# Another order of steps in the context job's mLSTM and attention pass, and a wait for state stores at the program's end

## The diff under test

For job P, outputs O move to the head of a pass; e2 and hma come into its first half; in the second half U and e4 come ahead of S, kw and W, the value step comes behind all of these, and the transposes of a finished tile (hm) behind the value step. Job S keeps its order. The states of P get a place in memory that the tail doesn't overwrite, and the wait for their stores moves from the end of the mix to the end of the program; the small store of m has a signal of its own and is still waited for at the mix's end.

```diff
@@ -143,7 +143,7 @@
     o_lat = [signal("o_lat%d" % i, 16) for i in range(2)]
     l_wq, l_wkv, l_cs, l_rep = signal("l_wq", 16), signal("l_wkv", 16), signal("l_cs", 16), signal("l_rep", 16)
     l_st = [signal("l_st%d" % i, 16) for i in range(2)]
-    o_st = signal("o_st", 16)
+    o_st, o_m1 = signal("o_st", 16), signal("o_m1", 16)
     l_wo = signal("l_wo", 16)
     o_gate = signal("o_gate", 16)
     l_gbc = [signal("l_gbc%d" % i, 16) for i in range(2)]
@@ -270,7 +270,13 @@
             J.chains = [(d, s, [2 * s + d, 2 * s + 1 - d], [True] * 2) for s in range(4) for d in range(2)]
             turns = list(range(8)) * 2
         NCH = len(J.chains)
-        J.Cst = two("Cst", [128, 4, 129], F32, NCH)
+        if isS:
+            J.Cst = two("Cst", [128, 4, 129], F32, NCH)
+        else:
+            below = B.at
+            B.at = B.end // 64 * 64 - 16384 - NCH * 2112
+            J.Cst = two("Cst", [128, 4, 129], F32, NCH)
+            states_at, B.at = B.at - NCH * 2080, below
         J.MX = N("MX", [128, 128], BF16)
         J.ML = N("ML", [64, 128], BF16)
         J.GX = N("GX", [128, 128], BF16)
@@ -349,7 +355,7 @@
             J.wo = N("wo", [128, 8, 1024], BF16)
         else:
             J.wo = N("wo", [128, 8, 1024], BF16, True)
-            assert B.at <= B.end - 16384
+            assert B.at <= states_at
 
 
         J.row_of = {}
@@ -415,7 +421,7 @@
         J.xmid = N("xmid", [128, 8, 1024], F32)
         J.rl = two("rl", [128, 512], BF16)
         J.ssc = two("ssc", [128, 4], F32)
-        assert B.at <= B.end - (8 * 2736 * 2 if isS else 16384)
+        assert B.at <= (B.end - 8 * 2736 * 2 if isS else states_at)
         B.at = keep + 16384
         J.xnc = two("xnc", [128, 1024], BF16, 8)
         assert B.at <= tail
@@ -557,30 +563,35 @@
             else:
                 ahead = J.full_of[p + 1] if p + 1 < 16 else None
                 if i == 0:
+                    yield "O", x
+                    if x.last:
+                        yield "e1", x
                     if p:
                         yield "inv", p - 1
+                    if z is not None:
+                        yield "e2", z
                     if ahead is not None:
                         if ahead.first:
                             yield "kT", ahead
                         yield "D", ahead
-                    yield "O", x
-                    if x.last:
-                        yield "e1", x
                     if z is not None:
-                        yield "e2", z
                         yield "e3", z
+                    if p:
+                        yield "hma", p - 1
                 else:
+                    yield "U", x
+                    if z is not None:
+                        yield "e4", z
                     if ahead is not None:
                         yield "S", ahead
                         yield "kw", ahead
-                    yield "U", x
-                    if p:
-                        yield "hma", p - 1
-                    if ahead is not None and ahead.state:
-                        yield "W", ahead
-                    if z is not None:
-                        yield "e4", z
-                        yield "hm", z
+                        if ahead.state:
+                            yield "W", ahead
+
+        def after(p, i):
+            z = J.full_of[p - 1] if p else None
+            if i and not J.isS and z is not None and z.last:
+                yield "hm", z
 
         x = J.full_of[0]
         for m in range(J.LA):
@@ -596,11 +607,12 @@
             p, i = divmod(n, J.K)
             if n + J.LA < 16 * J.K:
                 yield "st", n + J.LA
-            if i == 0:
+            if i == 0 or not J.isS:
                 yield from beside(p, i)
             yield "pv", n
-            if i:
+            if i and J.isS:
                 yield from beside(p, i)
+            yield from after(p, i)
             if i == J.K - 1:
                 yield "ev", p
         z = J.full_of[15]
@@ -1873,12 +1885,12 @@
             return
         for d in range(2):
             m = J.mb[0:1, 48 * (1 - d) + 32:48 * (1 - d) + 48].rearrange("o (s h) -> o s h", s=4)
-            sp.dma_start(out=o_m[:, d, :].unsqueeze(0), in_=m).then_inc(*o_st("m", d))
+            sp.dma_start(out=o_m[:, d, :].unsqueeze(0), in_=m).then_inc(*o_m1(d))
         for ci, (d, si, tiles, full) in enumerate(J.chains):
             q.wait_ge(*ml_dve.of(j, "C", J.last_of[ci]))
             sp.dma_start(out=o_C[si, d].rearrange("h k v -> k h v"), in_=J.Cst[ci][:, :, 0:128]).then_inc(*o_st(ci, "C"))
             sp.dma_start(out=o_n[si, d].rearrange("h k -> k h"), in_=J.Cst[ci][:, :, 128], allow_slow_non_contiguous=True).then_inc(*o_st(ci, "n"))
-        q.wait_ge(*o_st.of(len(J.chains) - 1, "n"))
+        q.wait_ge(*o_m1.of(1))
 
     def sync_tail(q, J):
         sp, j = nc.sync, J.s
@@ -1891,6 +1903,8 @@
         for ti in range(8):
             q.wait_ge(*up_pool.of(j, "xmid", 3, ti))
             sp.dma_start(out=J.yout[ti * 128:(ti + 1) * 128, :], in_=J.xmid[:, ti, :]).then_inc(*o_y(j, ti))
+        if not J.isS:
+            q.wait_ge(*o_st.of(len(J.chains) - 1, "n"))
         q.wait_ge(*o_y.of(J.s, 7))
 
     def up_before(qq, g, fb, n):
```

## What the kernel has to compute

```python
def step(carry, inp):                       # mLSTM, one chunk, one direction
    C, n, m = carry
    ...
    s = einsum('bhtk,bhsk->bhts', qc, kc) * w_intra
    num = einsum('bhts,bhsv->bhtv', s, vc) + w_inter[..., None] * einsum('bhtk,bhkv->bhtv', qc, C)
    den = sum(s, -1) + w_inter * einsum('bhtk,bhk->bht', qc, n)
    h = num / maximum(abs(den), exp(-m_t))[..., None]
    C_new = decay[..., None, None] * C + einsum('bhs,bhsk,bhsv->bhkv', w, kc, vc)
    ...
# both directions are summed, normed per head and gated by sigmoid(mo)
hm = rmsnorm(h_f + flip(h_b), mlstm_norm_g) * sigmoid(mo)
ha = softmax(q @ k.T * scale) @ v           # 8 heads
x = x + g1 * (concat([hm, ha], -1) @ w_out)
x = x + g2 * (square(relu(norm(x) @ w_mlp_up)) @ w_mlp_down)
# outputs: both groups' tokens, the context's ckv and k_rope, and its final states C, n, m of both directions
```

## The kernel as it stood

| | us |
|---|---|
| Median of 3 runs | 1447.67 |
| Lowest and highest | 1441.74, 1476.14 |
| The profiled execution's own time | 1444.37 |
| Its span on the slowest core | 1442.5 |
| Spans of all 8 cores | 1436.8 to 1442.5 |
| PE busy (share of the span) | 1124.3 (78%) |
| DVE busy | 592.0 (41%) |
| ACT busy | 598.2 (41%) |
| POOL busy | 387.4 (27%) |

### Profiler output for the unedited kernel

One profiled execution on the slowest core, in us unless ns is written; L12 is line 12 of the kernel. 1 busy time (PEld: TensorE's weight loads), 2 busy tenths in 40 slices (PEclk: granted clock), 3 DMA queues, 4 the chain that ended last, 5 costly groups with the idle time before them and its releaser, 6 DMA issues.

```text
span 1442.5 us, 19298 instructions; the slowest of 8 cores (1436.8 to 1442.5 us)
## 1 busy us (share of the span) xinstructions
PE 1124.3 (78%) x6186; PEld 544.6 (38%) x6289; DVE 592.0 (41%) x1095; ACT 598.2 (41%) x1232; POOL 387.4 (27%) x332
## 2 busy tenths in 40 slices
PE   0268875567999887999999917876786658999998
PEld 0124432333443333444444413433443324444443
DVE  0112332665554553643333322227476536333332
ACT  2034543557999996321121114456564323112111
POOL 1201101112221442523433410121033234343243
PEclk9879998788999998999999958988687569999999
DMA  9960101662000300974373861012002259661602
GB/s 160 175 122 22 60 30 34 112 105 43 2 1 1 59 1 28 232 121 57 60 117 50 192 167 34 13 33 56 1 1 23 23 106 196 92 96 34 106 23 95
DMA packets 62181, 103.97 MB, mean 72 GB/s; under 512 B 12452, under 2 KB 32708, under 8 KB 62084
## 3 DMA queue, kind: packets, MB, share of 16 engines
q0 software_dynamic: 35680, 64.02, 28.4%
q1 hardware_dynamic: 26404, 38.72, 9.9%
HBM read 153.55 MB, written 11.70 MB: 115 GB/s over the span
## 4 chain that ended last, share of the span: by engine, by line
PE 63%; DVE 11%; DMA 10%; ACT 7%; issue 6%; POOL 2%; DVEq 1%; POOLq 0%; SPq 0%; ACTq 0%
PE pbig_p L983 15%; PE psm_p L972 15%; PE pbig_p L682 5%; PE pst_s L841 5%; PE ppo_s L849 3%; DMA wi_S<-w_in 3%; PE pbig_p L696 3%; DMA waba_S<-w_ada 2%; PE pbig_p L951 2%; PE pbig_p L688 2%; PE psm_p L672 2%; DMA xt_P<-xp 1%; DMA xmid_S<-xs 1%; DMA o_n<-Cst_P 1%; ACT Eb_S L1146 1%
## 5 line engine op out<-in xcount | busy, mean ns | idle before, releaser
L1146 ACT ACTIVATE Eb_S<-pst_s,ssk_S 128x512 bf16<-128x512 f32 x288 | 172.5, 718 | 12.2 <-PE pst_s L841 11.9
L841 PE MATMUL pst_s<-QT_S,KT_S 96*128 96x512 bf16 x288 | 110.4, 385 | 6.6 <-ACT Eb_S L1146 3.4
L983 PE MATMUL pbig_p<-wd_P,ub_P 128*128 128x512 bf16 x501 | 111.6, 379 | 0.6
L983 PE MATMUL pbig_p<-wd_S,ub_S 128*128 128x512 bf16 x501 | 111.6, 379 | 0.6
L972 PE MATMUL psm_p<-h2T_S,wu_S 128*128 128x512 bf16 x502 | 111.3, 379 | 0.5
L972 PE MATMUL psm_p<-h2T_P,wu_P 128*128 128x512 bf16 x502 | 111.3, 379 | 0.5
L1781 POOL TENSOR_TENSOR xmid_P<-xmid_P,tmp_P 128x1024 f32<-128x1024 f32 x32 | 75.0, 2345 | 131.7 <-DVE tmp_P L1628 131.7
L1207 ACT ACTIVATE rl_P<-psm_p 128x512 bf16<-128x512 f32 x64 | 38.2, 597 | 171.9 <-PE psm_p L972 170.5
L1207 ACT ACTIVATE rl_S<-psm_p 128x512 bf16<-128x512 f32 x64 | 38.2, 597 | 171.6 <-PE psm_p L972 170.1
L1781 POOL TENSOR_TENSOR xmid_S<-xmid_S,tmp_S 128x1024 f32<-128x1024 f32 x32 | 75.0, 2345 | 127.4 <-DVE tmp_S L1628 127.4
L849 PE MATMUL ppo_s<-Eb_S,V_S 128*128 128x512 bf16 x266 | 100.9, 381 | 8.4 <-DVE poc_S L1486 8.3
(11 more groups left out here) (422 smaller groups left out, 1986.3 us busy)
## 6 DMA issues: line engine op xcount, KB each, us to landing
xt_S<-xs SPq DMA_DIRECT2D x16, 512.0 KB, 4.8
wabb_S<-w_ada POOLq DMA_DIRECT2D x8, 1024.0 KB, 8.4
wu_S<-w_up POOLq DMA_DIRECT2D x4, 2048.0 KB, 18.9
wd_S<-w_dn POOLq DMA_DIRECT2D x4, 2048.0 KB, 29.1
wu_P<-w_up POOLq DMA_DIRECT2D x4, 2048.0 KB, 20.3
wd_P<-w_dn POOLq DMA_DIRECT2D x4, 2048.0 KB, 29.0
wi_S<-w_in POOLq DMA_DIRECT2D x8, 684.0 KB, 30.5
wi_P<-w_in POOLq DMA_DIRECT2D x8, 684.0 KB, 23.7
```

The costliest lines, as they stand in the source:

```text
L841: mm = pe.matmul(ps[:, col:col + w], lhsT=J.KT[0:96, h, kt * 128:(kt + 1) * 128], rhs=J.QT[0:96, h, q0:q0 + w], start=True, stop=True)
L983: mm = pe.matmul(pb[:, nb * 512:(nb + 1) * 512], lhsT=ub[:, fb, cols], rhs=wd[:, fb, nb * 512:(nb + 1) * 512], start=fb == 0, stop=fb == 7)
L1146: e = act.activation(out=J.Eb[n % J.NE][:, col:col + w], in_=where[(j, "st", n)][:, col:col + w], func=AF.Exp, scale=J.ssk[:, kt, h:h + 1])
```

## Expected

The prediction took a pass of the context job to be bound by a loop through all engines, not one engine's load. Savings of 15 + 2.5 + 4.5 = 22 us gave 1425 us, 1.5% less, range 1410 to 1438.

## On the chip

The edit saved 0.78% of the run time.

| | before | after |
|---|---|---|
| Median, us | 1452.89 (15 runs) | 1439.23 (15 runs) |
| Profiled execution's own time, us | 1444.37 | 1439.23 |
| Its span on the slowest core, us | 1442.5 | 1437.7 |
| Spans of all 8 cores, us | 1436.8 to 1442.5 | 1429.1 to 1437.7 |

The ratio of after to before is 0.9922, with a 95% interval of 0.9901 to 0.9943. Of the 1447.67 us known before the forecast that is 11.3 us less (8.3 to 14.3). Runs in which one die was held at a lower clock are left out of the ratio but not of the medians.

A forecast was written before the change was run, and what follows sets the result against it.

The forecast's parts named there:

- The loop of a late pass: P's late passes: outputs, decays, value and score step, update, VectorE to qs and hand-overs take 9.5 us, 2 us less.
- the decays stay on the loop: P's late passes: the 3.3 us of decays still bound the pass, since the state update comes behind them.
- I take 3 us for each of the five long passes: P's late passes: five passes each get 3 us shorter, 15 us together, with TensorE perhaps granted the full clock partly.
- The 7 us that the prediction took for VectorE's bound: P's late passes: if TensorE gets the full clock, VectorE's 7 us bound a pass.
- 2 to 3 us for the other eleven together: P's mix: the eleven passes other than the five long ones save 2 to 3 us in total.
- I take 2 us back, leaving 4.5: Seam from mix to tail: the residual may wait behind the store on the same queue, cutting the 6.5 us gain.
- The 6.5 us that the prediction set for the wait: Seam from mix to tail: moving the wait for the stores gives 6.5 us, not the whole store.
- a pass as long as before: P's passes: the case for the range's high end, 1438 us, in which the pass does not get shorter.

## Review

### Why the prediction missed by half

The prediction was 1425 us, 22 less than before, in three terms: 15 us from five long passes near the end of P's mix, 2.5 from the other passes, and 4.5 from the wait that left the seam between mix and tail. The kernel gave 11.3 us (8.3 to 14.3). The stages below are means of eight cores; h is the result of one mLSTM unit, and a pass goes from one h to the next.

**The main cause of the outcome is the new order of the pass, and the moved wait gave nothing that was measured.** With the new order and the old wait the kernel's ratio was 0.9924; with the whole change it was 0.9922; with the moved wait alone 1.0012. The mix fell from 140.2 to 131.1 us, by five late passes of 9.5 us that took 11.6 before; the rest of the mix gained nothing in sum. There the outputs come ahead of the next unit's decays (3.3 us of TensorE at its lower clock), and the transposes of a finished tile no longer stand ahead of both, waiting 3.80 us for VectorE's gated tile (hmtok). Both parts are needed. With the outputs put back behind the decays a late pass took 11.8 us, and with only the outputs moved 10.9. These two kernels took 1462.0 us beside 1448.5 and 1464.0 beside 1450.7, one execution each; most of that loss is in the first seven passes, where TensorE's clock was 0.50 to 0.61 and not 0.85 to 0.92 as in the kernel before.

**The loop of a late pass was right.** The prediction summed outputs, decays, one value and one score step, update, VectorE's way from the new state to qs (the scaled queries, which the next outputs wait for) and hand-overs to 9.5 us at the lower clock; it measured 9.5 in the mean, for 11.6 before. The terms fit too, on core 6 for a pass of 9.63: outputs 0.8 us for 1.1, decays 3.3 as summed, value and score 0.8 for 0.9, update 0.75 for 0.5, VectorE to qs 3.7 for 3.3, hand-over 0.3 for 0.4. That the decays stay on the loop was right as well: with 1.4 us of them left out a pass took 8.6 us, 1 us less.

**The first step that failed: "I take 3 us for each of the five long passes".** That was the 2 us of the sum and 1 us for a clock that would rise in shorter gaps. The granted clock was 0.57 before and 0.50 after, though TensorE was busy 39.06 us of 48 instead of 31.56. The passes gave 2.1 us each, 10.6 us and not 15. The 7 us that the prediction took for VectorE's bound was too low as well. With the decays shortened and VectorE never idle ahead of the state update, a pass still took 8.7 us on core 0, though the clock was higher there (0.66 to 0.71 over the cores): VectorE was busy 7.4 of them, for 6.2 of 11.46 before, and waited 0.86 for the outputs. Its work grew mostly because two steps were stretched in the new order, each beside a step of GpSimd (the sum of h, the square of it): hmaT, the division of the attention's output, took 1.33 to 1.44 us instead of 0.69, and kw, the weighting of the keys, 1.21 instead of 0.85. The trace of the changed kernel shows how: hmaT starts at 1107.46 and ends 0.55 us after GpSimd's sum, which runs from 1107.09 to 1108.35, and kw ends 0.55 us after GpSimd's square. The page "SBUF — State Buffer" of the Trainium skill, section "Who interferes with whom", says that a VectorE instruction with two SBUF inputs contends with a GpSimd instruction that reads SBUF, and that the port pair they share is an exclusive lock; by that rule hmaT and kw, both with two SBUF inputs, stand still until GpSimd ends, and the trace agrees, with the same 0.55 us each time.

**The second: "2 to 3 us for the other eleven together".** They cost 1.5 us (9.1 from the mix less 10.6 from the late passes). The time to the first h fell by 3.3 us, as the second unit's decays no longer stand ahead of it (it stayed at 9.8 us when the outputs were put back behind the decays). But the steps from the ninth h to the tenth and from the fifteenth to the last grew by 1.6 us each; in the last one the decays of the last unit now lie between the outputs of the two h, where they had been done ahead of both. Why the other grew is not shown. The first seven passes grew by 1.1, with a first pass of 8.0 us for 5.8, and on some cores one or two passes of 7.2 us where others take 5.2. A part of what the order could have given there went into VectorE: kw takes 1.10 to 1.22 us in all of them but the first, instead of 0.68, again ending 0.55 us after a GpSimd step (the scaling of the state), and VectorE is busy 38.25 us of 45 on core 0, for 33.59 before. The slow passes hang on TensorE's decays: with 1.4 us of them left out the first pass took 5.2 us and none took 7.2.

**The third: "I take 2 us back, leaving 4.5".** The right mechanism, too small. The 6.5 us that the prediction set for the wait were one core's; over eight cores the gap from mix to tail closed by 5.5 us. Of these 4.9 came back and not 2, because the gate row and the residual rows that the tail needs first are issued on the same queue as the last state's n store of 512 single elements, and come to speed only when it is done. With the n stores left out, the stretch from the first output product to the MLP went from 41.1 back to 36.0 us. From the last h to the first product with the gate row there are 24.0 us before, 23.4 after and 17.7 without the n stores; the gate row lands 9.0 to 15.9 us after its issue with them and 5.2 to 7.0 without. The store had been on the path through a wait; now it is on it through the queue.

In sum: 4.4 us too much for the late passes, 4.0 for the others and 3.8 for the seam, of 22. That leaves 9.8 us by the stages, within the interval of the measured 11.3. From 1447.7 us, 11.3 less is 1436.4, at the upper end of the range of 1410 to 1438 (the median of all runs, 1439.2, lies just above it), and not for the reason that the range gave for that end, a pass as long as before.

What stays open: what holds TensorE's clock down in the mix. Both kernels with half of the new order ran the first passes at 0.50 to 0.61, with TensorE busy 36 to 38 of 45 us; the changed kernel ran them at 0.80 to 0.92 with 35 to 39. No run separates the gaps, their length or their place. Open as well: which move of the pass's second half matters, and why the gate row lands later still (12.4 to 17.9 us) with shorter decays.

### What to carry to other kernels

Before a wait for a store is moved off a seam, look at what the seam issues next on that store's queue: if the next stage's first operands come behind the store, the wait is only renamed. Making the small store cheap or sending it elsewhere first is the thing to try; here it was only left out, which brought 5 us of that stretch. In a loop through several engines, the place of a long step in the common order counts on both sides of it: sum the loop for the clock that the stretch has shown, add nothing for a clock that might rise, and look which steps of VectorE and GpSimd the new order brings side by side.

### What was not expected of the hardware

- A store of 512 elements of 4 bytes took 7.7 to 18.6 us from issue to landing. The last one on core 6 took 11.4, the last 8 of them with the DMA engines nearly idle (0 to 8 GB/s), and the loads behind it did not start in earnest until it had landed (209 GB/s soon after).
- VectorE's product of two SBUF tiles took 0.69 us alone and 1.44 us beside a GpSimd addition; the weighting of keys took 0.68 us alone, 0.85 in the late passes of the old order and 1.21 beside GpSimd's square, and the GpSimd step that starts while it runs took 1.60 us instead of 1.15. On cores 0 and 6 every stretched one ended 0.54 to 0.55 us after a GpSimd step.
- On core 0 of the changed kernel TensorE was busy 82% of a 48 us stretch (39.34 us) at a granted clock of 0.51, with no gap over 0.93 us, and 78% of the 45 us of the first passes (35.17) at 0.88. With shorter decays it was busy 60% of the 52 us of the late passes (31.30), with gaps of up to 2.7 us, at 0.70.
